# Retention sample states in two buffers, and cache pages spread over more chunks

## The edit

A second state buffer, `stateT`, is laid over constants (from the attention mask on) that are no longer read in the gate stage; state k uses buffer k % 2, with semaphores of its own. States 0 and 1 are loaded at the stage's beginning, state k + 2 at chunk 124 + 7k, the scaling of state k comes at chunk 115 + 7k, the update one chunk later, output and store at 118 + 7k (before: load at 112 + 7k, scaling three chunks later, update and store five, output six). The last two fox sequences begin at chunks 122 and 141 (before 120 and 136), so their last value pages fall into the retention projection, whose own-value steps move 8 chunks back. Semaphores are merged to free numbers.

```diff
-FIRST, LAP = 24, 16
+FIRST = 24
+STARTS = (24, 40, 56, 72, 88, 104, 122, 141)
...
-STATE0, STATE_LAP = 112, 7
-SCALE_AT, NEW_AT, OUT_AT = 3, 5, 6
+STATE0, STATE_LAP = 115, 7
+SCALE_AT, NEW_AT, OUT_AT = 0, 1, 3
...
-def due(c, at, first=FIRST, lap=LAP):
-
-    m, rest = divmod(c - first - at, lap)
-    return m if rest == 0 and 0 <= m < 8 else None
+def due(c, at):
+
+    return STARTS.index(c - at) if c - at in STARTS else None
...
+        stateT = place("stateT", [P, H_R, 2, 256], F32, at=(made["cst"][0] + where["mask"][0] * 4 + 31) // 32 * 32)
+        states = (stateS, stateT)
...
             def state_scale(k):
-                act.wait_ge(S["st_in"], k * 16 + 16)
+                act.wait_ge(st_in[k % 2], k // 2 * 16 + 16)
...
             def load_state(k):
-                pool.wait_ge(S["st_ps"], k + 1)
-                pool.wait_ge(S["st_stored"], k * 16 + 32)
-                pool.dma_start(stateS[:, :, :, :].rearrange("p h d e -> p (h d) e"),
-                               a["state_ret"][k:k + 1].rearrange("o h (d p) e -> p (o h d) e", p=P)).then_inc(S["st_in"], 16)
+                if k >= 2:
+                    pool.wait_ge(S["st_ps"], k)
+                    pool.wait_ge(st_stored[k % 2], k // 2 * 16)
+                pool.dma_start(states[k % 2][:, :, :, :].rearrange("p h d e -> p (h d) e"),
+                               a["state_ret"][k:k + 1].rearrange("o h (d p) e -> p (o h d) e", p=P)).then_inc(st_in[k % 2], 16)
+
+            def load_state_value(k):
+                if k:
+                    pool.wait_ge(S["st_new"], k)
                 pool.dma_start(vbc[:, :, :].rearrange("p h e -> p (h e)"), v_rows[k:k + 1, :].partition_broadcast(P)).then_inc(S["vb_in"], 16)
...
-            for c in range(FIRST, phYR.chunk0):
+            for c in range(FIRST, phYF.chunk0):
...
-                if c == STATE0:
+                if c == phG.chunk0:
                     pool.wait_ge(S["r_store_v"], 32)
                     pool.wait_ge(S["r_store_s"], 32)
                     pool.wait_ge(S["r_lo"], 4)
-                k = state_due(c, 0)
-                if k is not None:
-                    load_state(k)
-                k = state_due(c, NEW_AT)
+                    load_state(0)
+                    load_state_value(0)
+                    pool.wait_ge(S["multiplied"], phG.chunk0 + RING + 1)
+                    load_state(1)
+                k = state_due(c, OUT_AT)
                 if k is not None:
                     store_state(k)
+                    if k + 1 < DEC:
+                        load_state_value(k + 1)
+                k = state_due(c, STATE_LAP + 2)
+                if k is not None and k + 2 < DEC:
+                    load_state(k + 2)
...
             for j in range(len(phYR.chunks)):
                 multiply(phYR, 0, j)
-                if j == 1:
+                sample_step(phYR.number(0, j))
+                if j == 9:
                     own_values()
```

More of the change, by code:

```diff
@@ L60 @@
 VALUE_AT = (27, 31, 35, 39)
-STATE0, STATE_LAP = 112, 7
-SCALE_AT, NEW_AT, OUT_AT = 3, 5, 6
+STATE0, STATE_LAP = 115, 7
+SCALE_AT, NEW_AT, OUT_AT = 0, 1, 3
 LAST_STATE = STATE0 + 7 * STATE_LAP + OUT_AT
-def due(c, at, first=FIRST, lap=LAP):
-    m, rest = divmod(c - first - at, lap)
-    return m if rest == 0 and 0 <= m < 8 else None
+def due(c, at):
+    return STARTS.index(c - at) if c - at in STARTS else None
 def state_due(c, at):
-    return due(c, at, STATE0, STATE_LAP)
+    k, rest = divmod(c - STATE0 - at, STATE_LAP)
+    return k if rest == 0 and 0 <= k < 8 else None
 def shape_constants(SEQ, DEC, PAST, H_R):
@@ L216, in layer_kernel @@
         cst = place("cst", [P, n_const], F32)
+        stateT = place("stateT", [P, H_R, 2, 256], F32, at=(made["cst"][0] + where["mask"][0] * 4 + 31) // 32 * 32)
+        assert after("stateT") <= after("cst")
+        states = (stateS, stateT)
         par = place("par", [P, 104], F32)
@@ L321, in layer_kernel @@
         raw_in = [sem(f"raw_in{i}") for i in range(RING)]
+        st_in = [sem(f"st_in{i}") for i in range(2)]
+        st_stored = [sem(f"st_stored{i}") for i in range(2)]
         x_in = [sem(f"x_in{i}") for i in range(5)]
@@ L331, in layer_kernel @@
           r_s_sb r_mean_ps r_cen r_sq r_var_ps r_std r_y r_hi r_lo r_store_s r_store_v q_in page_used sc_made
-          mx_ps dg_made mb_ps sm_made ex_made es_made es_ps probT_made pv_ps ov_made ov_ps st_in vb_in st_scaled
-          st_new st_ps oe_made or_ps orS_made st_stored t_of t_mean_ps t_cen t_sq
-          t_var_ps t_std t_or t_hi t_lo mix_made mix_hi_made mix_lo_made u_made lnm_ps cen_made sq_made
+          mx_ps dg_made mb_ps sm_made ex_made es_made es_ps probT_made pv_ps ov_made vb_in st_scaled
+          st_new st_ps oe_made own_ps orS_made lf_stored t_of t_cen t_sq
+          t_std t_or t_hi t_lo mix_made mix_hi_made mix_lo_made u_made lnm_ps cen_made sq_made
           lnv_ps lnstd_made x1_made x1_hi_made x1_lo_made r_res g_made g_hi_made g_lo_made scaled x1_act_made
@@ L393, in layer_kernel @@
         phLast = Phase(plan, 1, down_chunks(1, 3 * 512))
-        assert phKV.chunk0 == 16 and phR.chunk0 == 48 and phG.chunk0 == STATE0 and phYR.chunk0 == 176
+        assert phKV.chunk0 == 16 and phR.chunk0 == 48 and phG.chunk0 == 112 and phYR.chunk0 == 176
         dm0 = where["dmask"][0]
@@ L675, in own_values @@
                     last = tr(X[:, 0, t * P:(t + 1) * P], ovE[:, t * P:(t + 1) * P], ident)
-                last.then_inc(S["ov_ps"], 1)
+                last.then_inc(S["own_ps"], 1)
             def sample_step(c):
@@ L818, in _ @@
                         ret_sum(sqR, 2, "r_var_ps")
+                    if it == 1 and j == 31:
+                        pe.wait_ge(S["r_s_sb"], 4)
+                        pe.wait_ge(S["r_std"], 2)
+                        zero_bank(2)
             def state_out(k):
@@ L824, in state_out @@
                     for i in range(H_R):
-                        last = mm(X[i * 32:i * 32 + DEC, 2, 0:256], qZ[:, i, d, 1:DEC + 1], stateS[:, i, d, :],
+                        last = mm(X[i * 32:i * 32 + DEC, 2, 0:256], qZ[:, i, d, 1:DEC + 1], states[k % 2][:, i, d, :],
                                   start=False, stop=False, skip_group_check=True)
@@ L832, in own_rows, with sample_sum @@
                     last = tr(X[:, 1, e * P:(e + 1) * P], ovE[:, e * P:(e + 1) * P], ident)
-                last.then_inc(S["or_ps"], 1)
-            def sample_sum(src, bank, signal):
+                last.then_inc(S["own_ps"], 1)
+            def sample_sum(src, bank):
                 for e in range(2):
                     last = mm(X[:, bank, 0:32], const("ones"), src[:, :, e, :], start=e == 0, stop=e == 1)
-                last.then_inc(S[signal], 1)
+                last.then_inc(S["own_ps"], 1)
             for it in range(phG.iters):
@@ L843, in _ @@
                     multiply(phG, it, j)
[L844 to L847, removed]
                     k = state_due(c, OUT_AT)
@@ L854, in _ @@
                         pe.wait_ge(S["orS_made"], 1)
-                        sample_sum(orS, 2, "t_mean_ps")
+                        sample_sum(orS, 2)
                     if c == LAST_STATE + 4:
                         pe.wait_ge(S["t_sq"], 1)
-                        sample_sum(small[:, 1, :].rearrange("p (h e b) -> p h e b", h=H_R, e=2), 1, "t_var_ps")
+                        sample_sum(small[:, 1, :].rearrange("p (h e b) -> p h e b", h=H_R, e=2), 1)
                     sample_step(c)
@@ L1097, in state_scale @@
             def state_scale(k):
-                act.wait_ge(S["st_in"], k * 16 + 16)
+                act.wait_ge(st_in[k % 2], k // 2 * 16 + 16)
                 for i in range(H_R):
-                    last = A(stateS[:, i, :, :].rearrange("p d e -> p (d e)"), stateS[:, i, :, :].rearrange("p d e -> p (d e)"),
-                             ACT.Copy, scale=gammas[i])
+                    st = states[k % 2][:, i, :, :].rearrange("p d e -> p (d e)")
+                    last = A(st, st, ACT.Copy, scale=gammas[i])
                 last.then_inc(S["st_scaled"], 1)
@@ L1123, in _ @@
                     if c == LAST_STATE + 5:
-                        act.wait_ge(S["t_var_ps"], 1)
+                        act.wait_ge(S["own_ps"], 3)
                         A(small[:, 2, 0:32], X[:, 1, 0:32], ACT.Sqrt, bias=eps_gn, scale=1.0 / 256.0).then_inc(S["t_std"], 1)
@@ L1131, in _ @@
                 split_hi(act, phYR, 0, j + AHEAD)
-                if j == 3:
+                sample_step(phYR.number(0, j))
+                if j == 11:
                     act.wait_ge(S["t_of"], 1)
                     A(ofT_hi[:, :, SEQ:T], small[:, 0, :].rearrange("p (h b) -> p h b", h=H_F), ACT.Copy).then_inc(S["t_hi"], 1)
-            act.wait_ge(S["st_stored"], 32 + 16 * DEC)
+            act.wait_ge(st_stored[0], 16 * DEC // 2)
+            act.wait_ge(st_stored[1], 16 * DEC // 2)
             with act.Fori(0, phYF.iters) as it:
@@ L1491, in state_new @@
                     for d in range(2):
```

(27 more changed lines are left out.)

## The program it belongs to

```python
def retention_chunk(q, k, v, state, log_g):        # sample: l = 1, 8 sequences, 4 heads, state 256 x 256
    ...
    o = o + jnp.einsum('bihd,bhde->bihe', q, state) * cross[None, :, :, None]
    new_state = jnp.exp(log_g * l)[None, :, None, None] * state + jnp.einsum('bjhd,bjhe->bhde', k * kdec[None, :, :, None], v)
    return o, new_state

def fox_sample(q, k_new, v_new, logf_new, k_past, v_past, logf_past):   # 8 sequences x 8 pages of 128 rows
    s_past = jnp.einsum('bqhd,bkhd->bhqk', q, k_past).astype(jnp.float32)
    ...
    p = jax.nn.softmax(sc, axis=-1).astype(v_new.dtype)
    return jnp.einsum('bhqk,bkhd->bqhd', p[..., :p_len], v_past) + jnp.einsum('bhqk,bkhd->bqhd', p[..., p_len:], v_new)

def trunk_layer(...):
    rq, rk, rv, rg, fq, fk, fv, logf, gr, gf = branch_inputs(h, w_in, b_f, pos)
    ...
    y_r = o_r.reshape(b, l, W_R) @ w_ret_proj
    y_f = o_f.reshape(b, l, W_F) @ w_fox_proj
    mix = (jax.nn.sigmoid(gr) * y_r + jax.nn.sigmoid(gf) * y_f) @ w_out
    ...                                             # then post-LN, SwiGLU FFN, per-layer embedding, post-LN
```

## The kernel as it stood

| what | value |
|---|---|
| median of 3 runs | 1870.82 us (1869.94 to 1878.73) |
| profiled execution, its own time | 1869.65 us |
| span of its trace | 1868.0 us |
| PE busy | 1769.2 us (95%) |
| DVE busy | 1021.5 us (55%) |
| ACT busy | 783.6 us (42%) |
| POOL busy | 117.8 us (6%) |
| bytes moved by DMA | 386.41 MB, mean 207 GB/s |

### One profiled run, no edit

The page is one execution under the profiler, slowest core; times in us unless marked ns, Lnnn a source line. Parts: engine busy times, 40 slices in busy tenths (PEclk is TensorE's granted clock), DMA queues, the critical chain, the costliest instruction groups (busy, mean ns, idle before and its releaser), DMA issues.

```text
span 1868.0 us, 37781 instructions
## 1 busy us (share of the span) xinstructions
PE 1769.2 (95%) x14270; PEld 1710.0 (92%) x14270; DVE 1021.5 (55%) x2119; ACT 783.6 (42%) x918; POOL 117.8 (6%) x198
## 2 busy tenths in 40 slices
PE   6999999999877799999879999999999999999996
PEld 5999989899767798999879999999999999999995
DVE  6457675875665545575655544444444444444544
ACT  5444434334343344343354455555433344444333
POOL 3001011111212110000000000000000000000000
PEclk9999999999888999999999999999999999999998
DMA  7558597887989997556425655555555655555551
GB/s 209 154 181 293 183 324 259 284 305 239 323 301 332 314 309 236 170 180 184 148 83 173 192 180 179 179 179 180 172 176 185 186 180 180 179 178 171 175 175 47
DMA packets 316594, 386.41 MB, mean 207 GB/s; under 512 B 14384, under 2 KB 291376, under 8 KB 316360
## 3 DMA queue, kind: packets, MB, share of 16 engines
q1 hardware_dynamic: 289760, 289.14, 49.7%
q0 software_dynamic: 26384, 95.83, 14.1%
q10 hardware_dynamic: 352, 0.12, 0.0%
HBM read 371.21 MB, written 13.84 MB: 206 GB/s over the span
## 4 chain that ended last, share of the span: by engine, by line
PE 80%; DMA 7%; DVE 6%; ACT 3%; issue 3%; POOLq 1%; POOL 0%; ACTq 0%; DVEq 0%; SPq 0%
PE acc L538 24%; PE acc L543 24%; PE acc L539 24%; DMA stateS<-in_state_ret 3%; DMA out_ret_state_sample<-stateS 2%; DMA page<-in_cache_v 1%; DVE pagesum L1318 1%; DVE stateS L1492 1%; PE X L886 1%; DVE wlo L472 1%; ACT whi L467 1%; PE X L667 1%; DMA raw<-in_w_in 1%; ACT stateS L1100 1%; DVE uT L1622 0%
## 5 line engine op out<-in xcount | busy, mean ns | idle before, releaser
L472 DVE TENSOR_TENSOR wlo<-raw,whi 128x1024 fp32r<-128x1024 f32 (+1 forms) x552 | 658.4, 1201 | 678.5 <-ACT whi L467 672.1
L467 ACT ACTIVATE whi<-raw 128x1024 fp32r<-128x1024 f32 (+1 forms) x552 | 568.3, 1038 | 666.3 <-PE acc L543 640.4
L538 PE MATMUL acc<-x_hi,whi 128*128 128x264 f32 x1664 | 415.5, 285 | 10.6 <-DVE x_lo L1631 6.8
L539 PE MATMUL acc<-x_lo,whi 128*128 128x264 f32 x1664 | 414.9, 285 | 0.0
L538 PE MATMUL acc<-hT_hi,whi 128*128 128x264 f32 x1408 | 367.8, 295 | 0.1
L539 PE MATMUL acc<-hT_lo,whi 128*128 128x264 f32 x1408 | 359.2, 290 | 0.0
L538 PEld LDWEIGHTS acc<-x_hi,whi 128*128 128x128 f32 x1664 | 313.6, 188 | 11.6 <-issue 7.2
L539 PEld LDWEIGHTS acc<-x_lo,whi 128*128 128x128 f32 x1664 | 315.0, 189 | 0.0
L538 PEld LDWEIGHTS acc<-hT_hi,whi 128*128 128x128 f32 x1408 | 272.0, 193 | 10.1 <-issue 8.3
L539 PEld LDWEIGHTS acc<-hT_lo,whi 128*128 128x128 f32 x1408 | 273.3, 194 | 0.6 <-issue 0.5
L543 PE MATMUL acc<-x_hi,wlo 128*128 128x264 f32 x1664 | 238.9, 286 | 0.0
(11 more groups left out here) (329 smaller groups left out, 1545.0 us busy)
## 6 DMA issues: line engine op xcount, KB each, us to landing
raw<-in_w SPq DMA_DIRECT2D x256, 512.0 KB, 3.7
raw<-in_w_in SPq DMA_DIRECT2D x176, 512.0 KB, 6.5
page<-in_cache_k POOLq DMA_DIRECT2D x64, 512.0 KB, 5.3
page<-in_cache_v POOLq DMA_DIRECT2D x64, 512.0 KB, 7.0
raw<-in_w_out SPq DMA_DIRECT2D x32, 512.0 KB, 4.3
raw<-in_w_pg SPq DMA_DIRECT2D x32, 512.0 KB, 3.6
stateS<-in_state_ret POOLq DMA_DIRECT2D x8, 1024.0 KB, 9.2
out_ret_state_sample<-stateS POOLq DMA_DIRECT2D x8, 1024.0 KB, 8.4
```

The costliest lines, as they stand in the source:

```text
L467: nc.scalar.activation(whi[:, s, 0:k, :], raw[:, s, 0:k, :], ACT.Copy).then_inc(S["hi_made"], 1)
L472: nc.vector.tensor_tensor(wlo[:, s, 0:k, :], raw[:, s, 0:k, :], whi[:, s, 0:k, :].bitcast(F32), ALU.subtract).then_inc(S["lo_made"], 1)
L538: mm(acc[c.acc][:, m, 0:T], w, xh[:, c.kt0 + t, :], start=c.first and t == 0, stop=False)
L539: mm(acc[c.acc][:, m, 0:T], w, xl[:, c.kt0 + t, :], start=False, stop=False)
```

## Expected

The gate stage was bounded by DMA bytes (209 us) and TensorE's work (212 us), so taken as 219 us, 20 us less; about 2 us given back in the retention projection left net 18 us: 1853 us, range 1842 to 1862.

## Measured

The edit hardly moved the run time (-0.35%).

The changed kernel takes 1864.68 us (median of 10 runs, 1861.89 to 1867.38) against 1871.09 us before: a ratio of 0.9965, 95% interval 0.9953 to 0.9978. That is 6.4 us less, a third of the 18 us forecast. The profiled execution took 1866.58 us, its span 1864.9 us.

A forecast was written before the change was run, and what follows sets the result against it.

The forecast's parts named there:

- the direction: Whole kernel: the change makes it faster, by over 0.5% with chance 0.88.
- the removed wait: Gate stage: TensorE's wait for the state, 37.3 us in 6 waits, falls away with the second buffer.
- a serial loop of store, load, scaling and update: Gate stage: one state buffer's loop is longer than seven chunks of some 3 us; the second buffer removes store and load.
- the length of the gate stage afterwards: Gate stage, 64 chunks in about 239 us before: claimed to take 219 us, 20 us less.
- two floors: Gate stage: about 73 MB at 351 GB/s take 209 us; TensorE's own work takes about 212 us.
- The granted clock: TensorE's clock in the gate stage, 0.81 to 0.93, should mostly return to 1.00, worth a few us more.
- The page shift: Some 2 MB of pages move from the gate stage into the retention projection, giving about 2 us back there.
- The rival in the prediction: Gate stage: state loads, stores and pages collide, waits return for pages and weights; about 1874 us, slower given 0.03.

## Review

### Why the prediction was wrong

The forecast was 1853 us, 18 us less than before; the kernel took 1864.68 us. The prediction had the direction and the removed wait right. It said that the one state buffer was a serial loop of store, load, scaling and update that held TensorE for 37.3 us, and that a second buffer would take it away. TensorE's wait fell to 6.3 us, and with the second buffer alone the kernel took 1856.94 us against 1870.65 us, 13.7 us less.

The step that failed is the length of the gate stage afterwards. I worked out two floors, 209 us by bytes over the best rate and 212 us by TensorE's own work, and took 219 us, 20 us less. The stage became 5.7 us shorter: its end came at 707.7 us instead of 713.4. By its bytes, 73 MB in 219 us, that asked for 333 GB/s on average; the changed kernel moved 319 from 473 to 707 us, though its best 30 us reached 371. An average rate says nothing of when the transfers are issued. **The main cause is that the change issues the load of one state and the store of the next one chunk apart, so that the two 1 MB transfers go out together.** At 560 us the 1 MB load and the 1 MB store went out 0.9 us apart, with a value row broadcast and pages around them; a key page then took 16.12 us to land, VectorE waited 12.6 us, TensorE 8.1 us for the page scores, and a weight chunk of 15.47 us followed in the chain. Moving the load two chunks earlier, nothing else, gave 1853.66 us against 1864.68; moving the store two chunks later instead gave 1853.17 us. Both have the bytes and the instructions of the changed kernel, so some 11 us of the missing gain were issue order, and neither total bytes nor TensorE's work. That the link is the key pages is read from the traces and not shown, as no run changed it alone. For it: TensorE's waits for the page scores in the stage fell from 18.2 to 8.4 us with the load moved and to 11.0 us with the store moved. Against it as the whole: with the load moved, TensorE was no busier from 560 to 590 us, where this burst stood (21.86 against 21.72 us), and gained before and after it.

A second step failed beside it. The granted clock was to come back mostly, and the 212 us of TensorE's own work took each chunk at the pace of a stage at clock 1.00. It did not: the clock was 0.81, 0.88, 0.94, 0.89, 0.94 and 0.95 in the stretches up to 650 us and 0.87 in the last one (before: 0.81 to 0.93 and 1.00). TensorE still fell idle for 34.4 of 234 us. With the store moved the clock was 1.00 in four stretches of eight. No run tells what the clock alone cost.

Moved apart, the stage does nearly what was forecast: with the earlier load its end came at 695.0 us, 18.4 us sooner, where 20 were predicted, and the kernel took 15.7 us less than the one before beside it (1869.40 us).

The page shift was priced at 2 us, all of it in the retention projection. That term was right where it was placed, 2.3 us there. What was missed is its price in the gate stage: put on the two state buffers the new starts cost 7.7 us (1856.94 to 1864.68 us), while in the kernel before they cost nothing (1871.04 against 1870.65 us). With load and store apart they cost 1.2 us, which is within the noise. The shift takes about 2 MB out of the busy stage and is still a loss, since it also moves the pages against the states, a phase that I did not look at. In the kernel with two buffers and the old starts a load and a store went out 1.7 us apart at the same place, with key pages among them that took 13.0 us to land, and yet VectorE waited only 2.2 us for key pages from 540 to 600 us. So as the traces read, the new starts do not put key pages into the burst; they make VectorE need one of them at once.

The rival in the prediction, that page and state transfers collide with the weights and the waits come back under another name, is what happened in part: ScalarE's wait for weights went from 15.2 to 63.1 us. It was given 1874 us, which is too high, because it took the whole wait to return. And that total is a poor measure: with the store moved later it stayed at 63.7 us while the time fell by 11.5 us. TensorE's idle time from 473 to 707 us follows the time roughly: 40.8 us before, 34.4 in the changed kernel, 27.2 with the store moved (there the window's last 11 us belong to the next stage).

Bytes matter too, or the bursts they come in, which this run does not separate. With 7.5 MB of the stage's 76 left out (three heads of four of most state loads and value rows) the kernel took 1850.91 us. But the kernels with the same bytes in better order came within 3 us of it.

### What to carry to other kernels

When a stage keeps the DMA engines near nine tenths busy, as this one does, double buffering takes a serial wait away but also frees the load to go out next to other large transfers; put the issues of load, store and pages on a time axis before counting the gain, and place them a few chunks apart. A shift of side work that moves bytes out of a busy stage has to be checked against the period of everything else there, since a good change of phase and a good change of bytes are not the same thing. Judge such a schedule by the idle time of the engine that sets the pace, not by the sum of an upstream engine's waits.

### What the runs showed of the hardware that was not expected

Large transfers of GpSimd's queue can push the weight stream far back for a time. At the stage's beginning the changed kernel issues both state loads (472.84 and 474.67 us). Of the weight chunks issued from 473 to 485 us the median took 17.3 us to land (12.9 us before). The queues of the changed kernel, first from 474 to 478 us and then from 479 to 491 us (packets, MB, share of the 16 engines):

```profile
q0 software_dynamic: 299, 1.09, 85.1%
q1 hardware_dynamic: 1, 0.00, 0.1%
```

```profile
q0 software_dynamic: 949, 3.52, 78.9%
q1 hardware_dynamic: 942, 0.95, 24.4%
```

In the first window the weight queue (q1) moved one packet, though a weight chunk had been issued at 474.2 us and another at 476.2; why is not shown. In the second one both queues moved nearly the same number of packets. The Trainium skill, "DMA: Bandwidth & Descriptors", section "Queues, rings and completion order", says that each DMA engine takes turns between the queues that have work, a packet at a time. Counted in the profile's packets, the trace agrees where both queues are busy: 949 against 942 here, 175 against 175 from 546 to 548 us. But a packet of GpSimd's queue carried 3.7 KB on average and one of the weights 1.0 KB, so even turns left the weights 0.95 of 4.47 MB, about a fifth of the bytes. A weight chunk is late, TensorE falls idle, and the granted clock from 473 to 500 us is 0.81 (it was 0.81 before too).

The broadcast of one sample's value row to 128 partitions counts as 512 KB and takes 12.0 us to land in the changed kernel's stage (median of 8), as long as a state's load of 1 MB (9.5 and 10.9 us). Its size is not the reason: cut to 128 KB, it still took 10.7 us (median of 7), while the query row's broadcast of 512 KB took 7.3 us. The value row is issued right behind a 1 MB store, and with the states in pieces of 256 KB it landed in 8.7 us, so much of its landing time seems to be that of the transfer ahead of it. Eight of these are 4 MB of the stage's 76.
